# Reordering VectorE, ScalarE and TensorE work inside one pass of a hybrid attention and recurrent layer

## What was changed

Only the order of calls within a body changes, on three engines. ScalarE does `decays(1)` ahead of `high_p(0)`, and `s_exp(2)` and `gate_l(1)` ahead of `low_o(0)` and `high_p(1)`. VectorE does two weight splits one place earlier, `norm_x` ahead of `select(0)`, `low_p(0)` after `one_less(1)`, and `softmax_b(2)`, `lru_tail(1)`, `lru_scan(1)` and `silu_l(1)` ahead of `add_o(0)` and `low_p(1)`. TensorE does `score(3)` ahead of `turn_x`.

```diff
@@ -978,8 +978,8 @@
                 gate_a(0)
                 s_exp(1)
                 first_decay(1)
+                decays(1)
                 high_p(0)
-                decays(1)
                 gate_a(1)
                 lru_root(0)
                 lru_root(1)
@@ -992,12 +992,12 @@
                 elif g > 1:
                     proj.high_w(act, 2 * g - 3)
                 s_copy(3)
+                s_exp(2)
+                if split_next:
+                    split_w(n, Q0)
+                gate_l(1)
                 low_o(0)
                 high_p(1)
-                if split_next:
-                    split_w(n, Q0)
-                s_exp(2)
-                gate_l(1)
                 if last:
 
                     act.wait_ge(*ring_ready.at(n, R_GA1 + 1))
@@ -1366,21 +1366,21 @@
                     proj.low_y(dve, 0, 0)
                 elif q == NQUART - 1 and g > 1:
                     proj.low_w(dve, 2 * g - 4)
+                if split:
+                    split_w(n, GA0)
                 differ_v(n)
                 conv(1)
                 low_u(1)
                 silu_l(0)
                 if split:
-                    split_w(n, GA0)
+                    split_w(n, GA1)
                 low_v(n, g)
-                if split:
-                    split_w(n, GA1)
+                if q < NQUART - 1:
+                    norm_x(n)
                 select(0)
                 top(0)
                 select(1)
                 top(1)
-                if q < NQUART - 1:
-                    norm_x(n)
                 input_x(0)
                 if split:
                     split_w(n, GL1)
@@ -1390,9 +1390,9 @@
                 top(2)
                 silu_a(0)
                 softmax_b(1)
-                low_p(0)
                 input_x(1)
                 one_less(1)
+                low_p(0)
                 silu_a(1)
                 lru_tail(0)
                 lru_scan(0)
@@ -1406,23 +1406,25 @@
                     proj.low_w(dve, 2 * g - 3)
                 select(3)
                 top(3)
-                add_o(0)
-                low_p(1)
+                softmax_b(2)
                 if split_next:
                     split_w(n, Q0)
                 lru_tail(1)
-                softmax_b(2)
                 if last:
 
                     silu_l(1)
+                    add_o(0)
+                    low_p(1)
                     proj.low_y(dve, 0, 1)
                     proj.low_w(dve, 4)
+                    gate_o(0)
                     lru_scan(1)
                     lru_gate(1)
-                    gate_o(0)
                 else:
                     lru_scan(1)
                     silu_l(1)
+                    add_o(0)
+                    low_p(1)
                     lru_gate(1)
                     gate_o(0)
                 softmax_b(3)
@@ -1609,9 +1611,9 @@
                 score(2)
                 project(n, GA1, par, split)
                 turn_p(0)
+                score(3)
                 if q < NQUART - 1:
                     turn_x()
-                score(3)
                 project(n, GL1, par, split, q < NQUART - 1)
                 weigh_v(0)
                 turn_p(1)
```

## The program it belongs to

```python
h = rmsnorm(x, ln_gain[l])
z = jnp.einsum('bsd,de->bse', h, w_in[l])
q, k, v, g_attn, x_lru, g_lru = jnp.split(z, SPLITS, axis=-1)
q = partial_rope(q.reshape(b, s, N_Q_HEADS, HEAD_DIM), cos, sin)
k = partial_rope(k.reshape(b, s, N_KV_HEADS, HEAD_DIM), cos, sin)
v = v.reshape(b, s, N_KV_HEADS, HEAD_DIM)
y_attn = swa_sink_attention(q, k, v, sinks[l])        # window 128, 16 q heads, 4 kv heads of 64
y_attn = rmsnorm(y_attn * jax.nn.silu(g_attn), attn_out_gain[l])
u = causal_depthwise_conv(x_lru, conv_w[l], conv_b[l])
y_lru = rg_lru(u, w_rgate[l], b_rgate[l], w_igate[l], b_igate[l], lru_lambda[l])
y_lru = rmsnorm(y_lru * jax.nn.silu(g_lru), lru_out_gain[l])
y = jnp.einsum('bse,ed->bsd', jnp.concatenate([y_attn, y_lru], axis=-1), w_out[l])
x = x + y
...
return rmsnorm(x, final_gain)
```

## Baseline

| what | value |
|---|---|
| median of 3 runs | 1403.35 us (1403.16 to 1404.63) |
| the profiled execution | 1403.35 us, span 1401.7 us |
| TensorE matmul busy | 1358.7 us, 97% |
| VectorE busy | 980.2 us, 70% |
| ScalarE busy | 846.7 us, 60% |
| GpSimd busy | 203.4 us, 15% |
| granted TensorE clock | 0.996 |

### Profiler output for the unedited kernel

One profiled execution on the slowest core, in us unless ns is written; L12 is line 12 of the kernel. 1 busy time (PEld: TensorE's weight loads), 2 busy tenths in 40 slices (PEclk: granted clock), 3 DMA queues, 4 the chain that ended last, 5 costly groups with the idle time before them and its releaser, 6 DMA issues.

```text
span 1401.7 us, 22300 instructions
## 1 busy us (share of the span) xinstructions
PE 1358.7 (97%) x6756; PEld 1108.3 (79%) x6756; DVE 980.2 (70%) x1663; ACT 846.7 (60%) x1728; POOL 203.4 (15%) x251
## 2 busy tenths in 40 slices
PE   8999998999999999999999999999989999999998
PEld 7877777878778787878778787878767888888886
DVE  5898888877777877778787868778776634344342
ACT  7869687858677676857677575857665312212220
POOL 2030312111120312112120212112120000000000
PEclk9999999999999999999999999999999999999999
DMA  8866767654545455454545565454626423233220
GB/s 304 276 231 223 243 216 254 253 189 161 184 168 181 182 181 201 164 203 147 185 169 202 180 233 193 156 185 169 211 75 211 147 64 120 75 105 97 82 90 30
DMA packets 98289, 243.22 MB, mean 174 GB/s; under 512 B 8112, under 2 KB 43056, under 8 KB 98224
## 3 DMA queue, kind: packets, MB, share of 16 engines
q1 hardware_dynamic: 91200, 217.79, 44.8%
q0 software_dynamic: 7024, 24.65, 4.5%
HBM read 179.49 MB, written 62.91 MB: 173 GB/s over the span
## 4 chain that ended last, share of the span: by engine, by line
PE 63%; DVE 13%; ACT 10%; issue 9%; DMA 2%; POOL 1%; ACTq 1%; DVEq 1%; SPq 0%; POOLq 0%
PE ring L1509 31%; PE acc_b L204 12%; PE ring L204 11%; PE ps_s L1548 2%; PE ps_tv L1572 2%; DVE hs L1353 2%; ACT p_sb L864 2%; PE ring L1586 1%; DVE o_sb L1285 1%; ACT p_hi L872 1%; ACT L864 1%; DVE ya L1293 1%; POOL rope L650 1%; DVE w_lo L1055 1%; DVE k_lo L1137 1%
## 5 line engine op out<-in xcount | busy, mean ns | idle before, releaser
L1509 PE MATMUL ring<-split,w_hi 128*128 128x512 f32 x2288 | 718.4, 395 | 1.9 <-DVE w_lo L1055 1.6
L1509 PEld LDWEIGHTS ring<-split,w_hi 128*128 128x128 f32 x2288 | 422.4, 188 | 96.5 <-issue 6.1
L1509 PE MATMUL ring<-split,w_lo 128*128 128x512 f32 x1144 | 446.9, 391 | 0.0
L1509 PEld LDWEIGHTS ring<-split,w_lo 128*128 128x128 f32 x1144 | 215.1, 188 | 46.1
L644 POOL TENSOR_SCALAR_AFFINE_SELECT p_hi_c<-p_hi 128x512 fp32r<-128x512 f32 x64 | 41.6, 650 | 590.4 <-ACT p_hi L872 590.4
L864 ACT ACTIVATE p_sb<-s_sb,smax 128x129 f32<-128x129 f32 x256 | 99.6, 392 | 0.6
L1799 ACT ACTIVATE w_hi<-res 128x1024 fp32r<-128x1024 f32 x15 | 15.9, 1060 | 134.4 <-DVE res L1869 134.4
L204 PE MATMUL ring<-split,y_own 128*128 128x512 f32 x384 | 91.2, 392 | 0.0
L204 PE MATMUL acc_b<-wo_rest,y_own 128*128 128x512 f32 x384 | 89.8, 390 | 1.2 <-DVE wo_rest L165 1.2
L1310 DVE SCALAR_TENSOR_TENSOR cu<-xl,prm,cu 128x512 f32<-128x512 f32 x96 | 72.1, 751 | 22.6 <-ACT cu L891 17.8
L204 PEld LDWEIGHTS acc_b<-wo_rest,y_own 128*128 128x128 f32 x384 | 71.9, 188 | 16.6 <-DVE wo_rest L165 1.7
(11 more groups left out here) (246 smaller groups left out, 2409.2 us busy)
## 6 DMA issues: line engine op xcount, KB each, us to landing
w_hi<-w_split_scratch SPq DMA_DIRECT2D x108, 512.0 KB, 3.2
w_lo<-w_split_scratch SPq DMA_DIRECT2D x108, 512.0 KB, 4.3
w_raw<-w_tiles_d SPq DMA_DIRECT2D x36, 512.0 KB, 4.3
w_split_scratch<-w_hi SPq DMA_DIRECT2D x36, 512.0 KB, 5.0
w_split_scratch<-w_lo SPq DMA_DIRECT2D x36, 512.0 KB, 5.7
y_scratch<-hs POOLq DMA_DIRECT2D x32, 256.0 KB, 3.9
y_scratch<-ya POOLq DMA_DIRECT2D x16, 512.0 KB, 5.0
rows<-y_scratch SPq DMA_DIRECT2D x8, 1024.0 KB, 7.7
```

The source lines that it names most:

```text
L1509: last = mm(bank(r), w[:, i % WSLOTS, k, :], h[:, par, k, :], start=(k == 0 and j == 0), stop=(k == KC - 1 and j == 2))
```

## A guess before measuring

TensorE, busy 97% of the span, was taken to bound the kernel. About 0.3 us in each of 11 ordinary bodies (3 us) and 1 us in four splitting bodies (4 us) gave 7 us: 1396.5 us, range 1384 to 1407.

## Timing with the edit

Slower: a run takes 0.64% more time than it did.

The changed kernel takes 1412.62 us (median of 4 runs, 1411.34 to 1414.53) against 1403.55 us before (4 runs): 1.0064 times as long, 95% interval 1.0047 to 1.0082. It is slower by about 9 us. The profiled execution took 1412.5 us, its span is 1410.9 us, 9.2 us more than before.

What follows compares the result with a forecast made beforehand.

Steps and rivals of the forecast that it cites:

- VectorE about 0.9 us earlier: On VectorE's chain to the attention sum: earlier squared-decay step, root, scan and x's low part, no exponentials wait; about 0.9 us gained.
- The normalisation's gain mostly absorbed: On VectorE, x's normalisation (1.28 us) moves ahead of the score selection; later waits for ScalarE should absorb most of the gain.
- The 0.46 us wait for the exponentials goes: On VectorE ahead of the third block's division: its exponentials no longer stand behind the first V product, so 0.46 us goes.
- The old wait, put at 0.6 us: TensorE before the last block's V product, waiting for VectorE's attention sum: the body shown loses about 0.6 us.
- A new wait of 0.3 to 0.5 us before the second V product: TensorE wants the second block's low part at 720.7, it lands near 720.8, its masked copy near 721.6: 0.3 to 0.5 us.
- A gain of 1 us in each splitting body: In the four bodies that split weights, said to hold the long waits: about 1 us gained each, 4 us together.
- The way named to the other side, 1412 us: VectorE gains nothing, 1 us new wait before second V product in 15 bodies, uncompensated: about 1412 us; slower overall given 0.21.

## Looking back

### Why the prediction was wrong

The forecast was a gain of 7 us, to 1396.5 us with 1407 us as its upper bound; the change cost 9 us, 1412.6 us.

**The main cause, as measured.** The change takes no work off VectorE's way through a body and sets other work ahead of things that TensorE waits for, in two places. (Of the 16 bodies, counted from 0, bodies 0 to 3 split weights; 4 to 11 are called ordinary.) In the splitting bodies a weight split now stands ahead of the convolution and x's normalisation ahead of the selection, with no idle time there to take them in: on the kernel before, the splits moved alone took 1406.3 us and the normalisation moved alone 1407.6 us, against 1403.9 us, and each lost 2.5 to 2.6 us in the first three bodies. The whole change without the reordering around the second block's low part (ScalarE's third exponentials and VectorE's division, scan and gate ahead of it) took 1408.3 us, with 3.4 us lost in the first three bodies. In the ordinary bodies the wait for the attention sum (26.2 us over all bodies) was exchanged for one of 25.7 us for the second block's low part, and bodies 4 to 11 lost 4.7 us; with the low part alone moved back up, right behind the division, they took 502.5 us, with 502.9 us before the change, and the kernel 1409.8 us. To both comes the clock: the changed kernel's granted TensorE clock fell to half seven times in place of three, and 4.6 us came back in three bodies once dummy matmuls filled the wait and the drops went.

**VectorE about 0.9 us earlier: wrong, and the step that failed first.** The forecast had the root, the scan and x's low part come earlier, since one minus the squared decay did. ScalarE's timeline, the kernel before, then the changed one:

```profile
705.74 0.80 ACT L929 ACTIVATE hs<-ra,prm 128x512 f32<-128x512 f32 x1
706.44 0.58 ACT L872 ACTIVATE p_hi<-ps_tv 128x512 fp32r<-128x512 f32 x1
706.92 0.81 ACT L935 ACTIVATE ra<-ra,prm 128x512 f32<-128x512 f32 x1
...
708.90 1.28 ACT L945 ACT_TABLE_LOAD   x1
```

```profile
584.33 0.80 ACT L929 ACTIVATE hs<-ra,prm 128x512 f32<-128x512 f32 x1
585.28 0.81 ACT L935 ACTIVATE ra<-ra,prm 128x512 f32<-128x512 f32 x1
...
586.66 0.58 ACT L872 ACTIVATE p_hi<-ps_tv 128x512 fp32r<-128x512 f32 x1
...
587.75 1.28 ACT L945 ACT_TABLE_LOAD   x1
589.04 1.15 ACT L945 ACTIVATE hs<-hs 128x512 f32<-128x512 f32 x2
```

In the first list these are the first decay of the second unit, the high part, the exponential that makes the next decay, and the table load for the root; the second list ends with the root. VectorE's one minus the squared decay, which the root needs, before and after:

```profile
708.43 1.06 DVE L1330 SCALAR_TENSOR_TENSOR hs<-a,hs 128x512 f32<-128x512 f32 x1
```

```profile
586.79 0.69 DVE L1330 SCALAR_TENSOR_TENSOR hs<-a,hs 128x512 f32<-128x512 f32 x1 [0.82 <-ACT a L941]
```

It did come earlier, as forecast: it ended 0.70 us ahead of the root's start before (710.19 us) and 1.56 us ahead of it after (589.04 us). But the root does not wait for VectorE. It waits for ScalarE's own list, which holds the same work in either order, and for a table load of 1.28 us. From the first decay to the table load it was 3.16 us before and 3.42 us after. The high part used to fill the gap between the first decay and the exponential that follows it in the list; with the two next to each other the second starts 0.95 us behind the first, and the high part comes after them. So in these two bodies the root, the scan, x's low part and the fourth maximum came 0.25 us later after a body's first gate matmul, not 0.9 us earlier. The end of the third attention sum, on which the fourth V product waited before, lay 44.8 us after that matmul before and 45.0 us after.

**The normalisation's gain mostly absorbed: right for ordinary bodies only.** With it moved alone they take 62.87 us, as before. For the bodies that split weights the forecast made no difference; there it costs.

**The 0.46 us wait for the exponentials goes: right, and paid away.** The division no longer waits. But in bodies 4, 8, 9 and 10 the second scan took 1.67 to 1.76 us in place of 1.28 us, since in the new order GpSimd's masked copy runs beside it. In the changed kernel, GpSimd in body 8, then the scan and GpSimd in body 11:

```profile
596.53 0.63 POOL L644 TENSOR_SCALAR_AFFINE_SELECT p_hi_c<-p_hi 128x512 fp32r<-128x512 f32 x1 [2.92 <-ACT p_hi L872]
```

```profile
788.47 1.28 DVE L1353 TENSOR_TENSOR_SCAN hs<-ra,h_carry,ri 128x512 f32<-128x512 f32 x1
...
788.81 1.37 POOL L644 TENSOR_SCALAR_AFFINE_SELECT p_hi_c<-p_hi 128x512 fp32r<-128x512 f32 x1 [3.24 <-ACT p_hi L872]
```

In body 8 GpSimd was first, 0.04 us ahead of the scan (596.57 us), and took 0.63 us, the scan 1.67 us. In body 11 the scan began first and took 1.28 us, and GpSimd's copy 1.37 us. The Trainium skill, SBUF — State Buffer, section "SBUF: two separate sides", says that a GpSimd operation that reads SBUF and a VectorE operation with two inputs in SBUF take a shared port pair as an exclusive lock, first come first served, and the loser blocks. These two pairs of durations agree with it. Where the two start closer together, the start in the trace does not tell which had gone first: in body 4 the scan's begins 0.05 us ahead of the copy's (343.99 and 344.04 us), and yet it was the scan that took long, 1.76 us. A long scan costs the body nearly half a microsecond: with dummy matmuls before the second V product it fell to body 5 in place of body 4, and body 4 went from 63.60 to 63.14 us, body 5 from 63.13 to 63.65 us.

**The old wait, put at 0.6 us: mis-sized.** The forecast worked out from the projections when TensorE could have come to the fourth V product. The kernel before shows it in that body:

```profile
735.44 0.47 PE L1572 MATMUL ps_tv<-p_hi,v_hl 128*128 128x512 f32 x1 [1.24 <-DVE o_sb L1285]
```

TensorE was there at 734.20 us, not near 734.8 us, and lost 1.24 us.

**A new wait of 0.3 to 0.5 us before the second V product: the right place, mis-sized.** It was 0.69 to 1.65 us in bodies 4 to 11, where the old wait of 1.24 us went. GpSimd's masked copy of the low part, put at no cost, held up the last of the four matmuls for another 0.4 us in each of them. VectorE's missing 0.9 us and the longer scan are most of the difference. So a body with the new wait at 0.69 us (7 and 11) gained 0.22 us, and one with 1.65 us (4, 8 and 10) lost 0.75 us. Of the 4.7 us that bodies 4 to 11 lost, 3.0 us are that loss in the four bodies with the long scan, 1.6 us the clock drop in body 9, and the other four bodies come to 0.1 us. The wait was also fixed to this place: with the low part put right behind the division it vanished, and one of 1.25 us came back before the fourth V product.

**A gain of 1 us in each splitting body: wrong.** It was not read from those bodies, and they do not hold the long waits as it said: before, bodies 0 to 2 waited 2.1 us each before the third V product, body 3 only 1.24 us before the fourth, and the longest wait, 4.6 us, was the last body's. The first three lose 1.2, 1.2 and 2.8 us. TensorE waits 1.3 to 1.4 us at the second gate matmuls of bodies 1 and 2 in place of 0.6 us, and 3.4 us before the second V product in place of 2.1 us before the third.

**The clock: not in the forecast at all.** No term of the sum stood for the four additional drops, of which 4.6 us came back when the wait was filled.

**The way named to the other side, 1412 us: the time by luck.** It was that VectorE gains nothing and a new wait of 1 us stands in each of 15 bodies with nothing later shortened. The time came so, but 15 waits of 1 us added to 1403.4 us make 1418 us, not 1412. In VectorE's missing gain it was right; the new wait is mostly longer than 1 us, the old one does go, and clock drops, moved splits and normalisation make up the rest.

**How the parts add.** The change without the reordering around the low part costs 4.4 us, and that reordering alone 1.5 us (0.9997 to 1.0023 times the time before), 6 us of 9. The two make each other dearer in the ordinary bodies: bodies 4 to 11 lose nothing without the reordering, 1.3 us with it alone and 4.7 us with both. Of the 3.4 us between, 1.6 us are the clock drop in body 9; the other 1.8 us are waits for the low part, in most bodies 0.2 to 0.3 us longer than with the reordering alone (1.65 against 1.34 us in body 8), as the root comes 0.25 us later. Without the reordering the later root cost these bodies nothing. Why a drop falls in one body and not in the next stays open: with the reordering alone body 14 has its drop as well and body 9 none, and in other variants the drops fell in other bodies.

### What to carry to other kernels

A wait named in the profile is the place where an engine's lag comes due, not its cause: move the work around it and the lag comes due at another meeting point, unless the lagging engine's own way gets shorter. Before an operation is counted as earlier, look at what its engine does in the slots before it; a list that is busy up to that point gives nothing when an input comes sooner. Stages that look alike but carry extra work (here four bodies with weight splits) have to be read from their own rows.

### What the runs showed of the hardware

The granted clock dropped to 0.50 for about 3.4 us, 1.7 us of TensorE's time, behind some waits and not behind others alike: of three successive bodies with the same wait of 1.6 us, one dropped. In that body the drop cost 1.6 us (65.24 against 63.61 us in its neighbours); in the first body, where TensorE waited 3.4 us for VectorE, it cost nothing (67.8 us with a drop and, with dummy matmuls in the wait, without one).

On ScalarE the square root's table load took 1.28 us, and the first root began 0.01 us after it (load at 587.75 us, root at 589.04 us); the activation ahead of the load had ended 0.02 us before it. The Trainium skill, ScalarE: Activation LUTs, section "What ACT_TABLE_LOAD costs", states 1283 ns for the load, which these rows bear out, and about 1380 ns of drain beside it, which they don't show: the switch took 1.3 us here.
